# Attention items taken in pairs of heads, with GLA's levels in a new place on TensorE

## The chip, the cores and the metric

The kernel runs on one core of a Trainium2 chip. The metric is the device time of one execution in microseconds (us). The engines are TensorE (PE), VectorE (DVE), ScalarE (ACT), GpSimd (POOL) and SyncE (SP, which here issues the transfers); each works through its own list of instructions in order and waits on semaphores for the others.

## What is computed

One decoder layer for a prompt of 256 tokens and, beside it, eight sequences of eight new tokens with a past of 256. The layer is a half feed-forward, a token mixing, and a second half feed-forward, each with a layer norm. The token mixing has two parts side by side: gated linear attention (GLA, four heads of 128 keys and 256 values, with a state per sequence) and a sparse attention of 16 heads of 64 that share four key heads, in three branches (compressed blocks, selected blocks, window), weighted by gates. The core of the reference:

```python
def token_mixing(h, ...):
    log_a = log_sigmoid(ga @ w_gla_gate2 + b_gla_gate2) / GLA_TAU
    o_g, gla_s = gla_chunked(gq, gk, gv, log_a, gla_s0)          # decayed attention + state
    o_g = head_rms_norm(o_g, gla_norm_g) * silu(gr)
    q = rope(nq)
    o_c, p_c = cmp_attention(q, k_cmp, v_cmp, qpos)              # softmax over 15 blocks
    o_s = sel_attention(q, qpos, idx, ok, k_slc, v_slc, n_sel)   # softmax over past and own rows
    o_w = window_attention(q, qpos, k_win, v_win, kpos)          # the same over the window
    g = sigmoid(ng)
    o_n = g[..., 0:1] * o_c + g[..., 1:2] * o_s + g[..., 2:3] * o_w
    return concat([o_g, o_n]) @ w_out, cmp_rows, slc_rows, win_rows, gla_s
```

With these lengths all blocks are selected, so the selected and the window branch are plain softmax attention over all rows up to the query.

## The kernel before

The feed-forwards and the projections take most of the time. Between the input projection (`projection`) and the output projection (`mix_projection`) stands `mixing_stage`, the only function that the change touches. It turns and rotates the projected rows, compresses blocks, and then runs a loop of slots written out by hand, the same number on every engine; what each engine does in a slot, and in which order, is fixed by the order of the calls there, and semaphores tie the engines together.

The loop has 40 items: 32 heads of a half prompt (128 queries; first the half `qt` 0 with 128 keys a branch, "narrow", then `qt` 1 with 256, "wide") and 8 sequences (all heads of eight new tokens in one tile of 128 rows). `LAG` is 3: in slot i PE does the scores of item i (`scores`, L1218 to L1222, for a sequence L1233 to L1236), turns the weights of item i-3 (`turn`, L1260 to L1264) and multiplies item i-4 with its values (`outputs`, L1277 and L1279, for a sequence L1289 and L1291), and then a step of GLA. There are 44 slots.

For an item, VectorE masks the scores in PSUM (L1441; for a sequence it copies them out first, L1434, L1435) and finds their maxima (L1453, L1465 to L1467), ScalarE takes the exponentials and their sums (L1637, L1639), and VectorE multiplies the weights by gate over sum (L1444 to L1474), one item behind. ScalarE copies the turned weights (`take`, L1653 to L1658), the turned keys of the sequences (`take_keys`, L1646; PE turns these in `turn_keys`, L1245, in two parts) and the results (`out`, L1666, L1674).

GLA works in levels: level lv adds to the attention tile `att` what crosses a boundary of 2^lv tokens. VectorE takes differences of the running decay (`difference`, L1350, L1351) and the query product (`q_level`, L1357), ScalarE the exponentials (`decay`, L1586), GpSimd the key product (`k_level`, L1524), PE the scores (`gla_scores`, L1132 to L1141) into the banks 6 and 7, and VectorE merges them (`merge`, L1375). Odd slots hold a level, even ones a sequence's state: PE multiplies the old state with the queries (`inter`, L1150) and keys with values (L1157, rows 0 to 63), ScalarE copies `inter` out (L1610), VectorE updates the state (L1384, four operations). A level and a state take two slots, so GLA's levels fill slots 0 to 16; then come eight outputs (L1168 to L1171), the final state (L1196) and the squares of a norm (L1204). VectorE takes the reciprocals (L1420), ScalarE the roots (L1628), GpSimd scales by `norm_g` (L1553) and ends the norm behind the loop (L1555 to L1567).

SyncE stores a state when it is updated and loads that of two sequences on into the same buffer; it loads past keys and values two sequences ahead.

Of the kernel before, what the change touches and what calls it, by code (L numbers as in the profile page):

```python
# [27 lines left out]
ACT = mybir.ActivationFunctionType  # L28
# [6 lines left out]
P = 128  # L35
# [35 lines left out]
def constants():  # L71
# [32 lines left out]
    for b in range(NB):  # L104
        c[b * TS:(b + 1) * TS, K_SEQ + b] = 1.0
    return c
# [720 lines left out]
def mixing_stage(L, s):  # L827
# [3 lines left out]

    nc, A, O, bank, proj = L.nc, L.A, L.O, L.bank, L.proj
# [14 lines left out]
    k_tok = L.sb("k_tok", [P, 3, GH * P], scope=s)  # L847
# [4 lines left out]
    k_one = [L.sb(f"k_one{i}", [NS, GH * P], scope=s) for i in range(2)]  # L852
# [12 lines left out]
    S_cmp = [L.sb(f"scores_cmp{i}", [P, 16], scope=s) for i in range(2)]  # L865
    PR = L.sb("probs", [P, RING, 2 * GW + 16], scope=s)
    PT = [L.sb(f"probs_turned{i}", [P, 5, P], scope=s) for i in range(2)]
    stat = [L.sb(f"stat{i}", [P, 5, 3], scope=s) for i in range(RING)]
    k_cmp = L.sb("k_cmp", [P, NB + 1, 2, 16], scope=s)
    v_small = L.sb("v_small", [48, NB + 1, 256], scope=s)  # L870
# [8 lines left out]
    R = PR[:].rearrange("p i w -> p (i w)")[:, 0:2 * KV * P].rearrange("p (n k m) -> p n k m", n=2, k=KV)  # L879
    xc, xs = (x[:].rearrange("p a b -> p (a b)").rearrange("p (i t) -> p i t", i=2) for x in PT)  # L880
# [15 lines left out]
    seq = {FIRST + EVERY * b: b for b in range(NB)}  # L896
    at_item = {b: i for i, b in seq.items()}
    NI = len(items)
    SLOTS = NI + LAG + 1
    turns = []  # L900
    for i in range(SLOTS):
        for n in range(2):
            if i + 2 - n in seq:
                turns.append(("k", seq[i + 2 - n], n))
        if LAG <= i < NI + LAG:
            turns.append(("p", i - LAG, 0))
    turn_no = {x: n for n, x in enumerate(turns)}

# [7 lines left out]
    for step in range(1, 2 * LEVELS + 1):  # L916
        if step % 2:
            gjobs += [("score", (step + 1) // 2, j) for j in range(parts((step + 1) // 2))]
        else:
            gjobs += [("inter", step // 2 - 1), ("state", step // 2 - 1, 0), ("state", step // 2 - 1, 1)]  # L920
    O_STEP = 2 * LEVELS + 1
    P_STEP, MS_STEP = O_STEP + 4, O_STEP + 5
# [7 lines left out]
    def last_score(lv):  # L930
# [3 lines left out]
    diffed, made_e, made_q, made_k, q_in, k_made, squared, rooted, o_step, o_inverse = (  # L934
        L.sem("gla_" + x) for x in ("diff", "e", "q", "k", "q_in", "k_one", "squared", "root", "o_step",
                                    "o_inverse"))
# [12 lines left out]
    scored, masked, maxed, exped, summed, weighed, turned, taken, small_taken, out_ready, out_taken = (  # L949
        L.sem("att_" + x) for x in ("scored", "masked", "maxed", "exped", "summed", "weighed", "turned",  # L950
                                    "taken", "small_taken", "out_ready", "out_taken"))

    def width(i):
        return GW if i in seq else (items[i][3] + 1) * P
# [17 lines left out]
    with nc.Block() as block:  # L972
        @block.sync
        def _(sp):
# [52 lines left out]
            for i in range(SLOTS):  # L1027
                if i >= 3 and i % 2 and (i - 3) // 2 < NB:
                    store_state((i - 3) // 2)
                if i >= 4 and i % 2 == 0 and 2 <= i // 2 < NB:  # L1030
                    load_state(i // 2)
                if i == 5:
                    sp.wait_ge(kv_stored, 16 * (6 + 2 + NB))
                    sp.wait_ge(cleared, 3)
                    for g, what in ((0, "slc_s"), (1, "win_s")):
# [832 lines left out]
```

## Time and profile before

| | us |
|---|---|
| median of 3 runs | 2824.31 (2822.68 to 2824.48) |
| the profiled execution's own time | 2824.61 |
| its span in the profile | 2822.4 |
| PE busy | 2718.7 (96%) |
| VectorE busy | 1563.6 (55%) |
| ScalarE busy | 460.6 (16%) |
| GpSimd busy | 762.9 (27%) |
| first scores of the slot loop, from the start of the span | 1425.4 |
| end of its last outputs | 1684.2 |

The span is what the profiler recorded of one execution; its own time is that of the same execution as the runs are timed.
### The profile page before, as it was taken

Reading aid. Unit: us, or ns where it says so; the run is one execution under the profiler, and the core shown is the slowest. Engines: PE = TensorE matmul, PEld = TensorE weight load, DVE = VectorE, ACT = ScalarE, POOL = GpSimd, SP = SyncE. Lnnn points to the kernel's source line nnn. Section 1 sums busy time; section 2 is a strip of 40 time slices with the busy share of each in tenths; the row PEclk is TensorE's granted clock in tenths of the full one; section 3 lists DMA queues with packets and bytes.
Section 4 is the critical chain, followed back from the end, with each engine's and each line's share of the span. In section 5 each row is a group of like instructions: output and inputs, shape, how many; then the busy total and the mean of one; then the engine's idle time right before and its main releaser. Section 6 shows DMA issues by size and latency. Waiting matters only on the chain. (4 is left out here: it accounts for less than half of the span.)

```text
span 2822.4 us, 45319 instructions
## 1 busy us (share of the span) xinstructions
PE 2718.7 (96%) x17691; PEld 2606.0 (92%) x17691; DVE 1563.6 (55%) x1539; ACT 460.6 (16%) x1106; POOL 762.9 (27%) x564
## 2 busy tenths in 40 slices
PE   8999999999999999999799989899999999999997
PEld 7999999899999979999477769789999999999996
DVE  5555556455555665554355565565565565565555
ACT  2110001111000140000344560131100000000002
POOL 1331332133133630000211034443223313323352
PEclk9999999999999999999777999989999999999998
DMA  6555555455555435674322316435455455555552
GB/s 185 149 154 159 149 148 145 129 149 158 157 149 149 133 97 154 180 149 119 119 91 75 104 42 147 111 105 149 134 164 149 136 162 149 140 143 163 149 138 78
DMA packets 735573, 384.97 MB, mean 136 GB/s; under 512 B 65546, under 2 KB 729994, under 8 KB 735194
## 3 DMA queue, kind: packets, MB, share of 16 engines
q1 hardware_dynamic: 735386, 384.17, 49.7%
q8 instruction: 32, 0.52, 0.1%
q14 instruction: 27, 0.22, 0.0%
q10 hardware_dynamic: 128, 0.05, 0.0%
HBM read 372.24 MB, written 16.00 MB: 138 GB/s over the span
## 5 line engine op out<-in xcount | busy, mean ns | idle before, releaser
L316 PE MATMUL bank<-xh_before,wh_before 128*128 128x320 f32 x2112 | 657.6, 311 | 14.0 <-DVE wl_before L334 13.9
L317 PE MATMUL bank<-xl_before,wh_before 128*128 128x320 f32 x2112 | 656.1, 311 | 0.0
L318 PE MATMUL bank<-xh_before,wl_before 128*128 128x320 f32 x2112 | 655.8, 311 | 0.0
L316 PE MATMUL bank<-xh_after,wh_after 128*128 128x320 f32 x1664 | 521.4, 313 | 23.7 <-DVE wl_after L334 15.2
L332 DVE CAST wh_before<-raw 128x2048 fp32r<-128x2048 f32 (+1 forms) x196 | 219.9, 1122 | 579.8 <-PE bank L318 537.6
L317 PE MATMUL bank<-xl_after,wh_after 128*128 128x320 f32 x1664 | 518.4, 312 | 0.0
L318 PE MATMUL bank<-xh_after,wl_after 128*128 128x320 f32 x1664 | 518.3, 311 | 0.0
L334 DVE TENSOR_TENSOR wl_before<-raw,wh_before 128x2048 fp32r<-128x2048 f32 (+1 forms) x196 | 463.5, 2365 | 6.7
L332 DVE CAST wh_after<-raw 128x2048 fp32r<-128x2048 f32 (+1 forms) x168 | 184.9, 1101 | 437.2 <-PE bank L318 435.3
L316 PEld LDWEIGHTS bank<-xh_before,wh_before 128*128 128x128 f32 x2112 | 399.6, 189 | 15.8 <-issue 12.3
L334 DVE TENSOR_TENSOR wl_after<-raw,wh_after 128x2048 fp32r<-128x2048 f32 (+1 forms) x168 | 409.5, 2438 | 5.8
L317 PEld LDWEIGHTS bank<-xl_before,wh_before 128*128 128x128 f32 x2112 | 399.5, 189 | 0.4 <-issue 0.4
L318 PEld LDWEIGHTS bank<-xh_before,wl_before 128*128 128x128 f32 x2112 | 399.6, 189 | 0.0
L552 POOL TENSOR_TENSOR proj<-proj 128x320 f32<-128x320 f32 x88 | 126.5, 1438 | 893.8 <-ACT proj L537 893.8
L316 PEld LDWEIGHTS bank<-xh_after,wh_after 128*128 128x128 f32 x1664 | 315.5, 190 | 29.5 <-DVE wl_after L334 15.8
L317 PEld LDWEIGHTS bank<-xl_after,wh_after 128*128 128x128 f32 x1664 | 316.3, 190 | 0.0
L318 PEld LDWEIGHTS bank<-xh_after,wl_after 128*128 128x128 f32 x1664 | 316.1, 190 | 0.0
L316 PE MATMUL bank<-ffn_hh,wh_after 128*128 128x320 f32 x704 | 217.9, 310 | 0.9 <-POOL ffn_hl L557 0.9
L316 PE MATMUL bank<-ffn_hh,wh_before 128*128 128x320 f32 x704 | 217.9, 309 | 0.0
L318 PE MATMUL bank<-ffn_hh,wl_before 128*128 128x320 f32 x704 | 217.5, 309 | 0.0
L317 PE MATMUL bank<-ffn_hl,wh_after 128*128 128x320 f32 x704 | 217.5, 309 | 0.0
L317 PE MATMUL bank<-ffn_hl,wh_before 128*128 128x320 f32 x704 | 217.5, 309 | 0.0
(239 smaller groups left out, 3253.2 us busy)
## 6 DMA issues: line engine op xcount, KB each, us to landing
raw<-in_w_ffn_in SPq DMA_DIRECT2D x176, 1024.0 KB, 5.6
raw<-in_w_ffn_out SPq DMA_DIRECT2D x128, 704.0 KB, 4.9
raw<-in_w_in SPq DMA_DIRECT2D x36, 1024.0 KB, 5.5
raw<-in_w_in SPq DMA_DIRECT2D x16, 512.0 KB, 5.2
raw<-in_w_out SPq DMA_DIRECT2D x16, 512.0 KB, 4.4
raw<-in_w_out SPq DMA_DIRECT2D x64, 128.0 KB, 4.2
proj<-in_cache_cmp_kv SPq DMA_DIRECT2D x64, 64.0 KB, 2.4
raw<-in_state_gla SPq DMA_DIRECT2D x8, 512.0 KB, 3.5
```

Of the source, the lines that this page charges most:

```text
L316: pe.matmul(out, L.wh[a][:, w], hi[:, k], start=(k == 0), stop=False)
L317: pe.matmul(out, L.wh[a][:, w], lo[:, k], start=False, stop=False)
L318: last = pe.matmul(out, L.wl[a][:, w], hi[:, k], start=False, stop=(k == nk - 1))
L332: dve.tensor_copy(L.wh[a][:, 0:n], L.raw[a][:, 0:n]).then_inc(L.hi[a], 1)
L334: dve.tensor_tensor(L.wl[a][:, 0:n], L.raw[a][:, 0:n], L.wh[a][:, 0:n].bitcast(F32), ALU.subtract).then_inc(L.split[a], 1)
L552: pool.tensor_tensor(hid, gate, up, ALU.mult).then_inc(product, 1)
```

## The change

Items become units, 16 pairs of heads and 8 sequences, first the eight narrow pairs, then sequences and wide pairs in turn; there are 25 slots. The two heads of a pair share one key tile's two halves (rows 0 to 63 and 64 to 127), and PE alternates between them matmul by matmul; so it does between the two halves of a sequence's tile, and between the two state banks, for which the new keys and values are also held in rows 64 to 127 (`k_new`, `v_gla`). The compressed scores of both heads are one matmul with a tile that has zeros across (`k_pair`). Scores of unit i+1 are made in slot i, weights of unit i-1 are scaled, turned and multiplied there. VectorE does the maxima of unit i first, then the sums and the first head's scaling of unit i-1; GpSimd scales the second head. A wide pair is turned in two goes, one of each head, with the next scores between. Scores go round the banks 0, 1 and 5; outputs have bank 4 alone.

GLA takes one slot for a level and the state of the level before (`gla_level`, `gla_rest`), on PE behind the turning and the next scores. `q_level` moves from VectorE to GpSimd. The four last steps of the norm's root move from GpSimd, a head at a time, to VectorE, all heads at once; the two products behind them move from behind the loop into slots 16 to 19.

```diff
-    LAG, NV = 3, 2
-    RING = LAG + 1
+    NV, RING = 2, 2
...
-    items = [(p, a, g, qt) for qt in range(2) for p in range(2) for g in range(G) for a in range(2)]
-    FIRST, EVERY = 9, 4
-    for b in range(NB):
-        items.insert(FIRST + EVERY * b, None)
+    units = [("pair", p, g, 0) for p in range(2) for g in range(G)]
+    for n in range(8):
+        units += [("seq", n), ("pair", n // G, n % G, 1)]
+    NU = len(units)
+    SLOTS = NU + 1
...
+    ring, ring_at, last_user, frees = (0, 1, 5), {}, {}, {}
...
             for i in range(SLOTS):                                    # SyncE
-                if i >= 3 and i % 2 and (i - 3) // 2 < NB:
-                    store_state((i - 3) // 2)
-                if i >= 4 and i % 2 == 0 and 2 <= i // 2 < NB:
-                    load_state(i // 2)
+                if 2 <= i < 2 + NB:
+                    store_state(i - 2)
+                if 3 <= i < 3 + NB - 2:
+                    load_state(i - 1)
...
             def gla_state(b):                                         # PE
...
-                for j in range(2):
-                    to, made = claim(("state", b, j))
-                    for h in (2 * j, 2 * j + 1):
-                        mm = pe.matmul(to[:, h % 2 * DV:(h % 2 + 1) * DV], k_one[b % 2][:, h * P:(h + 1) * P],
-                                       v_gla[0:NS, 2, h * DV:(h + 1) * DV], start=True, stop=True)
-                    mm.then_inc(made, 1)
+                to = [claim(("state", b, j)) for j in range(2)]
+                for h in range(2):
+                    for j in range(2):
+                        r = slice(j * NS, (j + 1) * NS)
+                        mm = pe.matmul(to[j][0][:, h * DV:(h + 1) * DV], k_one[b % 2][r, h * P:(h + 1) * P],
+                                       v_gla[r, 2, (2 * j + h) * DV:(2 * j + h + 1) * DV], start=True, stop=True)
+                        if h:
+                            mm.then_inc(to[j][1], 1)
...
+                    for n in range(2):                                # scores of a pair
+                        for a in range(2):
+                            r = slice(a * HD, (a + 1) * HD)
+                            pe.matmul(main(i, a)[:, n], proj[r, T_NQ + 4 * p + g, qt * P:(qt + 1) * P],
+                                      proj[r, T_KV + 4 + 4 * n + p, 0:w], start=True, stop=True)
+                    if i:
+                        pe.wait_ge(masked, 2 * i)
+                    pe.matmul(small[:, 0:32], proj[:, T_NQ + 4 * p + g, qt * P:(qt + 1) * P],
+                              k_pair[:, p].rearrange("p a n -> p (a n)"), start=True, stop=True).then_inc(scored, 1)
...
+            scores(0)                                                 # PE's slots
             for i in range(SLOTS):
-                for n in range(2):
-                    if i + 2 - n in seq:
-                        turn_keys(seq[i + 2 - n], n)
-                if i < NI:
-                    scores(i)
-                if LAG <= i < NI + LAG:
-                    turn(i - LAG)
-                if i > LAG:
-                    outputs(i - LAG - 1)
-                gla_step(i)
+                if i >= 1:
+                    turn(i - 1, 0)
+                if i + 1 < NU:
+                    scores(i + 1)
+                if i >= 1 and goes(i - 1) == 2:
+                    turn(i - 1, 1)
+                gla_level(i)
+                gla_rest(i)
+                if seq(i + 2) is not None:
+                    turn_keys(seq(i + 2), 0)
+                if i >= 1:
+                    outputs(i - 1)
+                if seq(i + 2) is not None:
+                    turn_keys(seq(i + 2), 1)
...
             def gla_step(g):                                          # VectorE
+                if g <= LAST:
+                    merge(g)
+                    if g + 2 <= LAST:
+                        difference(g + 2)
                     if g:
-                        state(lv - 1)
...
+                        state(g - 1)
...
+                elif g == MS_STEP + 4:
+                    dve.wait_ge(o_inverse, GH)
+                    dve.tensor_tensor(all_t, all_var, all_r, ALU.mult).then_inc(o_step, 1)
...
             for i in range(SLOTS):                                    # VectorE's slots
-                if i <= NI:
-                    item(i)
+                if i < NU:
+                    maxima(i)
+                if i >= 1:
+                    weights(i - 1)
+                    scale(i - 1)
                 gla_step(i)
...
+            def scale(i):                                             # GpSimd
+                st, wd, w = stat[i % RING], width(i), PR[:, i % RING, 1]
+                pool.wait_ge(summed, 3 * i + 3)
+                pool.tensor_scalar(w[:, 0:wd], w[:, 0:wd], st[:, 3, 1, 1:2], None, ALU.mult)
+                pool.tensor_scalar(w[:, WIN:WIN + wd], w[:, WIN:WIN + wd], st[:, 3, 1, 2:3], None, ALU.mult)
+                pool.tensor_scalar(w[:, CMP:CMP + 16], w[:, CMP:CMP + 16], st[:, 3, 1, 0:1], None, ALU.mult
+                                   ).then_inc(weighed_pool, 1)
+
+            def levels(lv):
+                k_level(lv)
+                pool.tensor_tensor(halves(QL, lv)[0], halves(q, lv)[0], halves(D_[lv % 2], lv)[0], ALU.mult
+                                   ).then_inc(made_q, 1)
...
+                if i >= 1 and heads(i - 1) == 2:                      # GpSimd's slots
+                    scale(i - 1)
+                if i < LAST:
...
+                    levels(i + 1)
...
             for i in range(SLOTS):                                    # ScalarE's slots
+                if i < NU:
+                    exps(i, 0)
+                if i >= 1 and goes(i - 1) == 2:
+                    take(i - 1, 0)
+                if i < NU and heads(i) == 2:
+                    exps(i, 1)
+                if i >= 1:
+                    take(i - 1, goes(i - 1) - 1)
                 gla_step(i)
+                if seq(i + 2) is not None:
+                    take_keys(seq(i + 2), 0)
+                if i >= 1:
+                    out(i - 1)
+                if seq(i + 2) is not None:
+                    take_keys(seq(i + 2), 1)
```

## Rows read from the trace of the kernel before

**Rows 1.** Windows: busy time (count) by engine, granted clock, DMA share, GB/s.

```profile
core 0: us, PE busy (x) PEld busy (x) DVE busy (x) ACT busy (x) POOL busy (x), PEclk, DMA share, GB/s
1425.40:1434.80 9.40, 7.25 (x48) 6.67 (x48) 5.24 (x11) 2.67 (x9) 3.78 (x3) 0.82 0.06 13
1434.80:1558.90 124.10, 123.12 (x663) 99.12 (x662) 75.86 (x262) 51.85 (x189) 17.17 (x14) 0.71 0.25 78
1558.90:1684.20 125.30, 119.50 (x768) 94.02 (x767) 77.92 (x282) 74.97 (x263) 25.39 (x32) 0.95 0.18 60
```

**Rows 2.** Waits in the slot loop: us in total, times, longest.

```profile
DVE bank L1441 <- PE bank L1222: 25.7, 21, 5.1
...
PE bank L1260 <- ACT raw L1646: 2.5, 5, 0.7
```

**Rows 3.** Windows: one stretch of the slot loop.

```profile
1529.00:1555.90 26.90, 26.90 (x102) 20.22 (x101) 8.15 (x32) 6.31 (x23) 0.00 (x0) 0.50 0.15 49
```

**Rows 4.** Timeline of PE, levels and states: start, length, group.

```profile
1485.41 1.99 PE L1157 MATMUL bank<-v_gla,k_one 64*128 64x256 f32 x8
...
1491.10 2.05 PE L1141 MATMUL bank<-xT 128*128 128x128 f32 x16
1493.08 0.71 PE L1218 MATMUL bank<-proj 64*128 64x128 f32 x4
...
1493.85 0.44 PE L1260 MATMUL bank<-cst,probs 128*128 128x128 f32 x2
...
1494.32 0.65 PE L1277 MATMUL bank<-probs_turned,kv_tok 128*64 128x128 f32 x4
...
1495.26 0.39 PE L1150 MATMUL bank<-q_samples,raw 128*128 128x8 f32 x2
...
1504.92 3.65 PE L1141 MATMUL bank<-xT 128*128 128x128 f32 x16
...
1511.45 1.95 PE L1150 MATMUL bank<-q_samples,raw 128*128 128x8 f32 x16
```

**Rows 5.** Timeline of PE, states beside scores.

```profile
1453.26 2.12 PE L1157 MATMUL bank<-v_gla,k_one 64*128 64x256 f32 x5
1454.76 0.79 PE L1218 MATMUL bank<-proj 64*128 64x128 f32 x2
...
1456.59 0.47 PE L1260 MATMUL bank<-cst,probs 128*128 128x128 f32 x1
```

**Rows 6.** Timeline of PE, sequences near the end.

```profile
1643.43 0.65 PE L1233 MATMUL bank<-raw,proj 128*64 128x256 f32 x2
...
1646.39 1.00 PE L1289 MATMUL bank<-probs_turned,past_rows_v 128*128 128x64 f32 x8
...
1661.16 0.65 PE L1233 MATMUL bank<-raw,proj 128*64 128x256 f32 x2
```

**Rows 7.** Timeline of VectorE, one item.

```profile
1567.50 0.43 DVE L1441 TENSOR_TENSOR bank<-bank,cst 128x256 f32<-128x256 f32 x1 [1.21 <-PE bank L1222]
1567.84 0.16 DVE L1444 TENSOR_SCALAR stat<-stat 128x3 f32<-128x3 f32 x1
...
1569.06 0.28 DVE L1472 TENSOR_SCALAR probs<-probs,stat 128x128 f32<-128x128 f32 x1
```

**Rows 8.** Groups by line and shape, slot loop: busy us, mean ns, idle before.

```profile
L1384 DVE SCALAR_TENSOR_TENSOR raw<-raw,decay_samples,bank 128x256 f32<-128x256 f32 x32 | 13.9, 477 | 15.7 <-PE bank L1157 15.6
L1420 DVE RECIPROCAL proj<-proj 128x320 f32<-128x320 f32 x4 | 8.6, 2148 | 0.0
...
L1553 POOL TENSOR_SCALAR proj<-proj,norm_g 128x320 f32<-128x320 f32 x8 | 8.7, 1088 | 0.0
L1524 POOL TENSOR_TENSOR xT<-proj 128x512 f32<-128x512 f32 x5 | 6.3, 1265 | 64.0 <-PE bank L1141 26.6 <-ACT proj L1586 25.6 <-PE bank L1135 11.7
...
L1637 ACT ACTIVATE probs<-bank,stat 128x256 f32<-128x256 f32 x32 | 14.8, 465 | 1.3 <-DVE stat L1467 1.0
L1628 ACT ACT_TABLE_LOAD x1 | 1.3, 1283 | 0.0
```

**Rows 9.** The page's DMA issues: KB each, us to landing.

```profile
raw<-in_state_gla SPq DMA_DIRECT2D x8, 512.0 KB, 3.5
```

More of the change, by code:

```diff
@@ L889, in mixing_stage, with seq, heads, width @@
     NJ, EARLY = len(tjobs), 12
-    items = [(p, a, g, qt) for qt in range(2) for p in range(2) for g in range(G) for a in range(2)]
-    FIRST, EVERY = 9, 4
-    for b in range(NB):
-        items.insert(FIRST + EVERY * b, None)
[L896 to L899, printed above, removed]
+    units = [("pair", p, g, 0) for p in range(2) for g in range(G)]
+    for n in range(8):
+        units += [("seq", n), ("pair", n // G, n % G, 1)]
+    NU = len(units)
+    at_unit = {x[1]: i for i, x in enumerate(units) if x[0] == "seq"}
+    SLOTS = NU + 1
+    def seq(i):
+        return units[i][1] if 0 <= i < NU and units[i][0] == "seq" else None
+    def heads(i):
+        return 1 if units[i][0] == "seq" else 2
+    def width(i):
+        return GW if units[i][0] == "seq" else (units[i][3] + 1) * P
+    def goes(i):
+        return 2 if units[i][0] == "pair" and units[i][3] else 1
     turns = []
     for i in range(SLOTS):
-        for n in range(2):
-            if i + 2 - n in seq:
-                turns.append(("k", seq[i + 2 - n], n))
-        if LAG <= i < NI + LAG:
-            turns.append(("p", i - LAG, 0))
-    turn_no = {x: n for n, x in enumerate(turns)}
+        if i >= 1:
+            turns += [("p", i - 1, n) for n in range(goes(i - 1))]
+        if seq(i + 2) is not None:
+            turns += [("k", seq(i + 2), n) for n in range(2)]
+    pairs = [sum(heads(j) - 1 for j in range(i)) for i in range(NU + 1)]
+    turn_no = {x: n for n, x in enumerate(turns)}
+    exp_no = [0]
+    for i in range(NU):
+        exp_no.append(exp_no[-1] + 3 * heads(i))
+    ring, ring_at, last_user, frees = (0, 1, 5), {}, {}, {}
+    for i in range(NU):
+        for a in range(heads(i)):
+            r = ring[len(ring_at) % len(ring)]
+            ring_at[i, a], frees[i, a] = r, last_user.get(r, 0)
+            last_user[r] = exp_no[i] + 3 * a + 2
+    def main(i, a):
+        w = min(width(i), PAST)
+        return bank[ring_at[i, a]][:, 0:2 * w].rearrange("p (n k) -> p n k", n=2)
     LAST = LEVELS
@@ L915, in mixing_stage @@
     gjobs = [("turn", t) for t in range(3)] + [("score", 0, j) for j in range(3)]
[L916 to L922, printed above, removed]
+    for step in range(1, LEVELS + 1):
+        gjobs += [("score", step, j) for j in range(parts(step))]
+        gjobs += [("inter", step - 1), ("state", step - 1, 0), ("state", step - 1, 1)]
+    O_STEP, MS_STEP = LEVELS + 1, LEVELS + 4
     gjobs += [("o", n) for n in range(2 * GH)] + [("final", i) for i in range(2)] + [("ms", h) for h in range(GH)]
@@ L1198, in gla_step @@
                         mm.then_inc(made, 1)
-                elif g < MS_STEP + 2:
-                    for h in (2 * (g - MS_STEP), 2 * (g - MS_STEP) + 1):
+                elif g == MS_STEP:
+                    for h in range(GH):
                         pe.wait_ge(squared, h + 1)
@@ L1503, in _ @@
             dve.wait_ge(k_ready, 1)
-            dve.wait_ge(cleared, 3)
+            dve.wait_ge(cleared, 4)
+            rows = bank[0][:, 0:NQ * 2 * NC].rearrange("p (b k n) -> p b k n", b=NQ, k=2)
+            for a in range(2):
+                r = slice(a * HD, (a + 1) * HD)
+                dve.tensor_copy(k_pair[r, :, a, 0:NC], rows[r, NB])
             dve.tensor_copy(k_cmp[:, :, :, 0:NC],
@@ L1579, in take_tokens @@
                     to = v_gla if what == "v" else L.kv_tok
+                    if what == "v" and t == 2 and n == 1:
+                        act.activation(v_gla[NS:P, 2, 512:1024], b[0:rows, :], ACT.Copy)
                     act.activation(to[0:rows, t, n * 512:(n + 1) * 512], b[0:rows, :], ACT.Copy
```

483 lines of the change are left out of this document (241 added, 242 removed).

## The prediction

> **What bounds the kernel now.** I read the table of stretches first. The slot loop of the mixing stage runs from 1425.4 to 1684.2 us, 258.8 us, and PE is busy through almost all of it: 133.5 us with GLA's levels and states at a granted clock of 0.82 and then 0.71, and 125.3 us with GLA's output and the rest of attention at 0.95 [rows 1]. The table of waits says the same from the other side: VectorE's long wait is for the scores on PE, 25.7 us in total, while PE's own wait for a turned key came to 2.5 [rows 2]. So PE sets the pace: three items lie between a score and the turning of its weights, and nothing that another engine does for one head holds PE back.
>
> Last the clock beside what PE did. From 1529.0 to 1555.9 PE was busy without a gap and had half clock, 0.50 [rows 3]. The price of that: a level of 16 records takes 1.98 us at full clock, from its start to the next work's at 1493.08, and at half 3.5 (3.65 less what the last one trails) [rows 4]. I use these two, a ratio of 1.76, throughout.
>
> **What the change does to PE.** Two heads, or two halves of a sequence, now issue matmuls on different halves of the array. That such pairs overlap can be seen before: at half clock eight state matmuls (64 rows) and a neighbouring head's scores (the other 64 rows) took 3.33 us together, from 1453.26 to 1456.59 [rows 5]. One after the other, at full clock, the states take 1.92 (a group of 1.99 less its trail) and the scores 0.77 (1493.08 to 1493.85) [rows 4], at half clock 4.7 together. So halve the paired work: 16 narrow heads' scores at 0.77 and outputs at 0.94 (1494.32 to 1495.26) [rows 4]; for 16 wide heads, of twice the columns but not twice the fixed part, an estimate of 1.2 and 1.4; eight sequences' scores 2.35 (1643.43 to 1646.39, less a turning of 0.6) [rows 6]; eight states 1.92. That is (12.3 + 15.0 + 19.2 + 22.4 + 18.8 + 15.4) / 2 = 51 us less work at full clock. If PE stayed the bound, that would be the gain.
>
> **What it does to the order.** PE does not stay the bound. The lag falls from three to one, and GLA's level stands on PE behind the turning of the previous pair and behind the next scores. In slot i VectorE does the maxima of pair i, then the sums of pair i-1; GpSimd scales that pair's second head; PE turns it; next come the next scores, level i, `inter`, ScalarE's copy of it (both state banks are claimed at once, and one is `inter`'s), the state matmuls and VectorE's four state updates. Only behind these stand VectorE's next maxima. It is a ring through four engines, each link waiting for the one before.
>
> The links for levels 4 to 7, at full clock (in brackets with turning, scores and level at half):
> - Maxima of two narrow heads: two maskings at 0.34 from start to start [rows 7], two reductions of as many columns 0.33 each, four small operations with their waits: 1.95. The sums, three small ones each waiting for the last: 0.65.
> - GpSimd's scaling by a factor per partition at 128, 128 and 16 columns, which no row shows. The nearest is 1.09 us for 320 columns [rows 8]. From below, in proportion to the columns: 0.9. From above, each at that price: 3.3. I take 1.6, nearer the lower end, since two operations have 0.4 of the row's columns and one almost none. VectorE's own (0.28 for 128 columns) [rows 7] lies beside it.
> - The second head's turning 0.55 (0.9), next scores 0.9 (1.45), level 2.0 (3.5), the first two from the transposes and scores between 1493.08 and 1494.32 [rows 4].
> - `inter` 1.9 [rows 4], its copy 0.35 with the wait, states 1.0 (half of 1.92), four updates of 0.48 [rows 8]: 1.95.
>
> Together 12.85 (15.25). Levels 1 to 3 have a third part, 0.6 (1.05): 13.45 (16.3). Slot 0 is 12.0 (12.6), since its copies of turned keys stand on ScalarE behind two heads' exponentials; slot 8, with the last level and the first sequence, 12.3 (14.3). GLA's part is 12.0 + 3 x 13.45 + 4 x 12.85 + 12.3 = 116 us at full clock; in brackets 12.6 + 48.9 + 61 + 14.3 = 137. Which? From the previous outputs to the next turning PE now rests about 4 us in each slot, and before it had half clock without rest. I take the brackets: turning, scores and level at half, the rest full.
>
> The query product that moves to GpSimd is no link: about 1.3 for 512 columns [rows 8], behind each level, some 10 us before the next.
>
> By the Trainium skill (GPSIMD Engine Reference, § 4.1 Engine selection) GpSimd takes about twice VectorE's time with two inputs and is roughly at line rate with one. By that the scaling would cost what VectorE's does, 0.6, and eight slots would take 8 us off the sum; the 1.09 us for one input speaks against it.
>
> **The tail.** Wide pairs and sequences alternate. A round of two slots runs: the last sequence's result copied 0.9; the new one's exponentials 1.4 and the first head's turned weights 0.65, on ScalarE; the second head's turning 0.9; its copy 0.65; keys, outputs and keys on PE 0.6 + 1.45 + 0.7; key copy 0.65; exponentials of two wide heads 2.4 (per head twice 0.47, the rest small) [rows 8]; the sequence's turned weights 1.05; its outputs 2.75 (two groups, the first 1.00 long, each with a small one) [rows 6]. The sum is 14.1, say 14.2 with the waits. Before, one sequence and three heads took 17.7 (1643.43 to 1661.16) [rows 6]; less one head at 3.6 that is 14.1 too. So in the tail the ring gives nothing.
>
> Seven rounds 99.4, less 1.9 for the last, without keys; half a round before 6.1, the way into it 4.1, the last pair 4.6: 112.3. GLA's outputs, final state and squares add about 18.2 of PE, unchanged from before, of which 5 fall into gaps: 13.2. VectorE's four reciprocals of 2.15 [rows 8] and the Newton steps that come to it exceed its gaps by about 3. ScalarE's roots between two table loads of 1.28 [rows 8] add 4.1, which now stand in the ring. Sum 132.6; for the clock one microsecond a round, 7 (nothing to 18).
>
> **Sum.** 137 + 132.6 + 7 = 276.6 against 258.8: 17.8 us more. Outside the loop a small clearing and a few copies lie beside PE's work on the compressed rows; if that cover is gone, 2 us. SyncE now issues a state's load one slot ahead of its use, behind the previous state's store; it lands 3.5 us after issue [rows 9], twice that behind a store, and is needed some 8 us into the slot: hidden, with 1 us to spare. On 2824.6, the profiled execution's own time (0.3 above the median of the runs), that is 2842 us.
>
> **The rivals.** *Full clock, faster.* The ring is the same, but the paired matmuls keep PE at full clock. For it: 0.95 in the second part [rows 1]. Against it: the rest in each slot. Then 116 + 132.6 = 248.6, 10.2 less: 2814. It decides against my forecast once about 0.63 of the 28 us between the two is gone.
> *PE stays the bound.* 51 us less, and some 8 from the clock: 2766. This needs links of the ring to overlap, which their order on VectorE forbids. The Trainium skill (TensorEngine Tiling (Array Packing), § Theoretical Speedup) gives up to twice the speed where a dimension is 64 or less; the overlapped rows agree.
> *No change.* Part of the clock's price and a cheap scaling meet, within 5.6 us.
> *Half clock throughout GLA.* `inter` and the states slow down too: slots of 17.7 to 18.8, GLA 156, the tail some 20 more: 308.6, 2874. For it: 1529.0 to 1555.9 before.
> *The pairs do not overlap.* Scores in the ring cost 0.8 more, outputs 1.4; over the slots about 25 above my sum: 2867.
>
> **Chances.** My forecast 0.40 (its own range 2832 to 2855, by GpSimd's ends, -5.6 and +13.6, and the clock's), full clock 0.25, PE the bound 0.06, no change 0.15, half clock 0.09, no overlap 0.05. 0.2% of the time, 5.6 us, is about what a measurement of this kernel can tell from no change. So faster 0.31, same 0.15, slower 0.54. The range, 2800 to 2876, reaches from the full-clock case with the cheap scaling to the half-clock one.
>
> **What would show it.** Right: PE waits some 4 us in each early slot for a scaling; the level follows at half clock; 15 to 16 us from level to level; VectorE waits for the state matmuls; in the tail ScalarE has few gaps and rounds take 14. Wrong: 13 us from level to level at a clock of 1.0; GpSimd's scaling near 3 us; PE waiting for a state's load; a pair's scores one behind the other.

## The result, and the profile after

The changed kernel takes 2857.64 us (median of 4 runs, 2852.74 to 2861.94), the kernel before 2824.39 (2822.68 to 2825.4) beside it: a ratio of 1.0123, interval 1.0110 to 1.0136, slower by 33 us. In the experiments below, one of the ten executions of the last variant of "all three" (unfilled) took 4403 us at a granted clock of 0.588, and that variant's median is the one of the other nine.

| profiled execution, us | before | after |
|---|---|---|
| its own time | 2824.61 | 2852.74 |
| span | 2822.4 | 2851.0 |
| first scores of the slot loop | 1425.43 | 1419.37 |
| end of its last outputs | 1684.2 | 1715.97 |
| the loop | 258.8 | 296.6 |
| GpSimd busy | 762.9 | 805.1 |

The loop is 37.8 us longer. In this execution, the shortest of the four, the work ahead of the loop took 6.1 less and that behind it 3.2 less, which makes up the span's 28.6. The change hardly touches either: it adds some small copies ahead of the loop, where the last 45.4 us held as much work of PE as before (33.9 us busy against 33.8), and takes two of GpSimd's products out behind it.

The table of stretches, with the columns of [rows 1]: first GLA's part (slots 0 to 8) and the tail, then the two pieces that the experiments are compared by, from level 0 to the second sequence's scores and from there to the end.

```profile
core 0: us, PE busy (x) PEld busy (x) DVE busy (x) ACT busy (x) POOL busy (x), PEclk, DMA share, GB/s
1419.40:1565.80 146.40, 107.07 (x642) 83.95 (x643) 71.59 (x191) 48.43 (x180) 53.04 (x49) 0.67 0.19 58
1565.80:1715.90 150.10, 128.40 (x802) 97.85 (x802) 73.38 (x216) 70.73 (x243) 33.50 (x40) 0.73 0.18 60
...
1428.10:1567.30 139.20, 103.50 (x618) 80.88 (x618) 69.62 (x184) 46.18 (x171) 53.01 (x49) 0.66 0.20 60
...
1567.30:1715.90 148.60, 126.93 (x797) 96.83 (x796) 73.38 (x216) 69.65 (x237) 33.50 (x40) 0.73 0.18 59
```

Before, PE was busy for 123.1 of 124.1 us in the levels [rows 1]. Now it rests for 39 of GLA's 146 us, at a clock no higher than before (0.67), and the tail, which ran at 0.95, runs at 0.73. Who waits is seen in the waits of GLA's part (us in total, times, longest):

```profile
DVE xT L1414 <- PE bank L1167: 51.5, 16, 6.3
ACT inter L1677 <- PE bank L1176: 50.5, 8, 7.4
...
PE bank L1293 <- DVE probs L1522: 31.0, 9, 5.6
...
DVE raw L1423 <- PE bank L1184: 12.2, 6, 3.7
...
PEld bank L1293 <- POOL probs L1587: 4.1, 8, 0.6
```

In [rows 2] VectorE waited for scores, and PE for almost nothing. Now everybody waits in turn: PE's turning for the scaled weights (31.0), VectorE for the level (51.5) and the states (12.2), ScalarE for `inter`. One slot of the timeline (start, length, group; only the links of the ring and what runs beside them), from level 4 to level 5:

```profile
1490.20 2.94 PE L1167 MATMUL bank<-xT 128*128 128x128 f32 x16
...
1493.16 1.92 PE L1176 MATMUL bank<-q_samples,raw 128*128 128x8 f32 x16
...
1493.81 1.31 DVE L1396 TENSOR_TENSOR proj<-xT 128x512 f32<-128x512 f32 x1
1494.53 1.73 POOL L1592 TENSOR_TENSOR xT<-proj 128x512 f32<-128x512 f32 x1
1495.04 1.76 DVE L1397 TENSOR_TENSOR proj<-xT 128x512 f32<-128x512 f32 x1
1495.12 0.22 ACT L1677 ACTIVATE inter<-bank 128x64 f32<-128x64 f32 x1 [5.42 <-PE bank L1176]
1495.49 2.08 PE L1184 MATMUL bank<-v_gla,k_one 64*128 64x256 f32 x8 [0.41 <-ACT inter L1677]
...
1497.55 1.66 DVE L1423 SCALAR_TENSOR_TENSOR raw<-raw,decay_samples,bank 128x256 f32<-128x256 f32 x4 [0.75 <-PE bank L1184]
...
1499.12 0.76 DVE L1482 TENSOR_TENSOR bank<-bank,cst 128x256 f32<-128x256 f32 x2
...
1501.37 0.17 DVE L1505 TENSOR_SCALAR stat<-stat 128x6 f32<-128x6 f32 x1 [0.32 <-issue]
...
1502.00 0.28 DVE L1520 TENSOR_SCALAR probs<-probs,stat 128x128 f32<-128x128 f32 x1
1502.06 0.70 POOL L1585 TENSOR_SCALAR probs<-probs,stat 128x128 f32<-128x128 f32 x1 [4.31 <-DVE stat L1515]
...
1502.93 1.46 PE L1293 MATMUL bank<-cst,probs 128*128 128x128 f32 x4 [3.77 <-DVE probs L1522]
...
1503.31 0.33 POOL L1587 TENSOR_SCALAR probs<-probs,stat 128x16 f32<-128x16 f32 x1
...
1504.74 1.23 PE L1248 MATMUL bank<-proj 64*128 64x128 f32 x8
...
1506.34 1.41 PE L1167 MATMUL bank<-xT 128*128 128x128 f32 x5
```

From start to start: level 2.96, `inter` 1.96, copy 0.37, states 2.06, updates 1.57, maxima 2.25, sums 0.63, scaling 1.64 (to 1503.64), the rest of the turning 1.10, next scores 1.60. The sum, 16.14, is the whole slot. Four engines share the ring, and one of them at a time is at work on it.

The tail, one round of a sequence and a wide pair a line, the last line with the end:

```profile
1616.40:1630.80 14.40, 11.91 (x95) 8.86 (x94) 12.52 (x29) 11.30 (x32) 2.29 (x3) 0.88 0.65 240
1630.80:1649.10 18.30, 14.52 (x97) 10.68 (x96) 16.84 (x32) 9.46 (x38) 10.92 (x11) 0.72 0.22 66
1649.10:1669.10 20.00, 18.62 (x95) 13.81 (x94) 7.49 (x26) 8.20 (x31) 8.85 (x11) 0.50 0.15 46
1669.10:1685.70 16.60, 15.22 (x97) 11.47 (x96) 7.18 (x26) 7.90 (x30) 2.29 (x3) 0.68 0.10 33
1685.70:1715.90 30.20, 24.07 (x137) 18.27 (x136) 8.87 (x32) 11.99 (x48) 4.58 (x6) 0.57 0.00 1
```

A round takes 14.4 us at 0.88 and 20.0 at 0.50. The clock is not all of it: the round of 18.3 us has VectorE busy for 16.8 us, with two of the norm's reciprocals and further steps of the norm in it. What the clock is worth in the others is tried below.

### The profile page after: what moved, and what is told of

Its sections match the earlier page's. It is cut to its first block and busy times, and to the rows that moved or that the text cites. A ratio compares the mean times of both kernels' runs of the same rounds, so it can differ in the third digit from the quotient of the medians.

```text
span 2851.0 us, 45077 instructions
## 1 busy us (share of the span) xinstructions
PE 2698.4 (95%) x17659; PEld 2584.1 (91%) x17659; DVE 1550.1 (54%) x1393; ACT 450.9 (16%) x1068; POOL 805.1 (28%) x605
## 5 line engine op out<-in xcount | busy, mean ns | idle before, releaser
L317 PE MATMUL bank<-xh_after,wh_after 128*128 128x320 f32 x1664 | 521.7, 314 | 22.2 <-DVE wl_after L335 13.7
```

Of the source, the lines that this page charges most:

```text
L317: pe.matmul(out, L.wh[a][:, w], hi[:, k], start=(k == 0), stop=False)
```

## The experiments

My theory: two things make the loop longer, the ring of links in GLA's slots and PE's half clock, which follows from a PE that no longer has enough to do. Its rivals: the ring alone, or the clock alone. The runs change VectorE's or PE's order, or fill PE's rest with work that nothing reads, or both. Beside them the kernel before had medians of 2822.8 to 2823.6 us and single executions of 2815 to 2839, so a difference below some 5 us between two medians tells little; the pieces inside the loop tell more.

**Level first on PE:** the first two parts of levels 1 to 8 ahead of the turning; the third, in levels 1 to 3, stays.

```diff
...
+                if 1 <= i <= LAST:
+                    gla_scores(i, range(2))
                 if i >= 1:
                     turn(i - 1, 0)
                 if i + 1 < NU:
                     scores(i + 1)
...
-                gla_level(i)
+                if i == 0:
+                    gla_level(i)
+                elif i <= LAST:
+                    gla_scores(i, (2,))
                 gla_rest(i)
```

> The changed kernel, with the first two parts of GLA's levels 1 to 8 issued on PE ahead of the turning of the previous pair instead of behind the turning and the next scores; a third part stays behind them. Theory of the ring (a slot is the sum of the links PE, VectorE, GpSimd, ScalarE, one behind the other): the level runs while VectorE does maxima and sums and GpSimd scales, so its 2.0 us (full clock) to 3.5 us (half) leave each of eight slots: 16 to 28 us less than the changed kernel, 2830 to 2842 us, and about 13 us from level to level in place of 16.5. Theory of the clock (PE is slow, the order costs little): PE does the same work, the time stays within 6 us of 2857.

Measured: 2833.53 us, 24.1 less than the changed kernel. The two pieces:

```profile
1429.60:1546.00 116.40, 101.15 (x620) 80.15 (x618) 67.93 (x184) 46.33 (x171) 53.25 (x49) 0.69 0.24 72
...
1546.00:1696.20 150.20, 126.76 (x797) 95.33 (x796) 74.57 (x216) 69.78 (x237) 33.49 (x40) 0.73 0.18 59
```

From level 2 to level 7 the level's starts stand 12.5 to 13.1 us apart, as expected of the ring. (Level 1 now starts 4.1 us behind level 0, level 2 17.2 behind that, and the step to level 8 is 9.5.) The first piece is 22.8 us shorter than in the changed kernel at nearly the same clock (0.69 against 0.66). The tail is no shorter than before the edit (150.2 against 148.6). So the place of the level, a piece of PE's work that waits for no weight, was the dearest of the parts that were tried one by one.

**Maxima ahead of the state updates.**

```diff
                 if g <= LAST:
                     merge(g)
                     if g + 2 <= LAST:
                         difference(g + 2)
+                    if g + 1 < NU:
+                        maxima(g + 1)
                     if g:
                         state(g - 1)
...
             for i in range(SLOTS):
-                if i < NU:
+                if i < NU and (i == 0 or i > LAST + 1):
                     maxima(i)
```

> The changed kernel, with VectorE's maxima of the next pair ahead of the four state updates in slots 0 to 8, instead of behind them at the start of the next slot. Theory of the ring: one link, the maxima's 1.95 us, leaves each of eight or nine slots: 16 to 18 us less, about 2841 us, 14.5 us from level to level. Theory of the clock: no change beyond 6 us, since no work of PE is saved.

Measured: 2854.39 us, 3.3 less; 15.5 us from level to level on average, 0.9 less in place of 2. The ring loses a link, but VectorE's own list takes its place. The timeline of the slot at 1494:

```profile
1498.53 1.31 DVE L1396 TENSOR_TENSOR proj<-xT 128x512 f32<-128x512 f32 x1
...
1499.76 1.76 DVE L1397 TENSOR_TENSOR proj<-xT 128x512 f32<-128x512 f32 x1
1500.22 1.14 PE L1184 MATMUL bank<-v_gla,k_one 64*128 64x256 f32 x8 [0.41 <-ACT inter L1679]
...
1501.44 0.75 DVE L1484 TENSOR_TENSOR bank<-bank,cst 128x256 f32<-128x256 f32 x2
...
1503.28 1.65 DVE L1423 SCALAR_TENSOR_TENSOR raw<-raw,decay_samples,bank 128x256 f32<-128x256 f32 x4
```

The states are done at 1501.36 and their updates begin at 1503.28: from the second merge on VectorE goes through differences, maxima, updates, sums and scaling without a rest. Its wait for the states fell from 9.7 to 2.6 us over the levels 1 to 8. So 7.1 us was the rest that the maxima found to go into, less than half of the 16 expected.

**Weights early as well:** in the slots of the tail too VectorE does the maxima of pair i+1 and then the weights of pair i; the second part of the diff is GpSimd's.

```diff
+                    if g + 1 < NU:
+                        maxima(g + 1)
+                    weights(g)
+                    scale(g)
                     if g:
                         state(g - 1)
...
             for i in range(SLOTS):
-                if i >= 1 and heads(i - 1) == 2:
-                    scale(i - 1)
+                if i < NU and heads(i) == 2:
+                    scale(i)
```

> The changed kernel, with VectorE's maxima of pair i+1, the sums and the scaling of pair i and GpSimd's scaling of pair i all within slot i, ahead of the state updates, so that the turning in slot i+1 waits for no weight. Theory of the ring: maxima, sums and scaling, 4.2 us, leave the ring in the GLA slots, which take 10.5 to 12 us each; GLA's part falls by 35 to 45 us; the tail, which is a ring through ScalarE, gives little: 2812 to 2822 us, which is faster than before. Theory that VectorE's own work binds (some 9 us busy a slot): slots of 9.5 to 10.5. Theory of the clock alone: PE's rest of 4 us goes, the level falls from 3.5 to 2.0 us but the slot not under 13: 2825 to 2835 us.

Measured: 2839.25 us, 18.4 less, outside both ranges that were expected. The first line is the stretch from level 0 to level 8:

```profile
1430.30:1535.60 105.30, 91.51 (x559) 72.91 (x559) 56.89 (x166) 40.77 (x155) 44.47 (x49) 0.68 0.23 69
...
1548.00:1699.60 151.60, 130.27 (x797) 98.46 (x796) 72.97 (x216) 70.25 (x244) 31.46 (x40) 0.71 0.18 60
```

From level 1 on the turning waits for hardly a weight (1.0 us in all up to level 8), but slots are 10.9 to 15.3 us, not 10.5 to 12: PE is busy for 91.5 of 105.3 us, at 0.68. That the clock comes back when PE's rest goes was a miss: by PE's busy time the same work, mostly at half clock, nearly fills the slot by itself.

**PE's rest filled.** The added turnings stand where bank 3 is free and the weights are not there yet.

```diff
             def turn(i, go):
                 if turn_no["p", i, go]:
                     pe.wait_ge(taken, turn_no["p", i, go])
+                for n in range(0 if go else 18 if i < LAST else 4):
+                    pe.transpose(bank[3][:, 0:P], ident, ident)
```

> The changed kernel, with PE turning a constant block (a result that nothing reads) while it waits for the scaled weights: 18 turnings of 128 columns ahead of the turning in slots up to 8, about 3 us at full clock, and 4 in each slot behind. Nothing in the order of the other work changes. Theory that the clock carries the loss: PE no longer rests, keeps 2.4 GHz, a level takes 2.0 us, slots fall from 16.5 to 13 us and the tail's rounds to 14.2: 30 to 45 us less, 2812 to 2827 us. Theory of the ring with the clock as a smaller part: at most 10 us less, or more time where the turnings run at half clock (18 take 5 us then) and reach past the rest that they fill: 2847 to 2870 us.

Measured: 2838.58 us, 19.1 less.

```profile
1431.00:1558.20 127.20, 105.49 (x768) 86.28 (x766) 68.41 (x184) 46.05 (x170) 53.34 (x49) 0.84 0.22 66
...
1558.20:1698.60 140.40, 122.23 (x857) 94.86 (x856) 73.00 (x216) 69.80 (x239) 33.45 (x40) 0.83 0.19 63
```

Between the two theories: the clock rises to 0.84 and 0.83 in the two pieces, 12 us go from the first and 8 from the second, and five of the seven slots from level to level take 13.2 to 14.1, but the order's part remains.

**Only the tail filled,** with 8 turnings a slot (`0 if go else 0 if i < LAST else 8`).

> The changed kernel with its own order everywhere, and 8 filling turnings ahead of a turning in the later slots alone; none in slots up to 8. It prices the clock in the tail by itself. Theory that the tail's excess over the forecast (149 us for its last part against 104 to 112 at full clock) is PE's half clock: 13 to 20 us less than the changed kernel, 2838 to 2845 us, rounds of 14 to 18 us in place of 14 to 20. Theory that the tail is bound by ScalarE's order whatever the clock: no more than 5 us less, 2852 to 2857 us.

Measured: 2843.81 us, 13.8 less. The first piece (139.7 us at 0.68) is that of the changed kernel, the last one 14.7 us shorter; two of its rounds stand behind it:

```profile
1570.60:1704.50 133.90, 118.15 (x917) 92.61 (x916) 75.35 (x216) 69.93 (x237) 33.52 (x40) 0.92 0.20 66
...
1631.00:1649.50 18.50, 15.79 (x111) 12.11 (x110) 16.24 (x31) 9.19 (x35) 10.91 (x11) 0.78 0.24 70
1649.50:1664.90 15.40, 13.60 (x111) 10.25 (x110) 9.47 (x26) 8.58 (x31) 8.86 (x11) 0.93 0.16 46
```

The round of 20.0 us at 0.50 takes 15.4 at 0.93 here; the one with the norm's steps is no shorter (18.5 against 18.3). This is what the clock cost in the tail, less what the added turnings themselves took.

**Level first and rest filled,** both edits, with 14 turnings in slots up to 8 and 4, 8 or 12 behind.

> The changed kernel with GLA's level issued first on PE, as in the run with the level first, and with PE's rest ahead of a turning filled by 14 turnings of a constant block in slots up to 8 and by 4 in each later slot. The two runs that did one of the two each took 21 to 24 us off the loop of the changed kernel. Theory that the order of the ring and PE's half clock are two separate parts of the loss: the links at full clock without the level are maxima 1.95, sums 0.65, scaling 1.6, turning 0.55, scores 0.9, inter 1.9, copy 0.35, states 1.0, updates 1.95 = 10.9 us a slot; GLA's slots fall from 12.9 to about 11, the tail as in the run with the rest filled (137 us for its last part in place of 149): 2806 to 2816 us, faster than before. Theory that both took away the same wait (the rest that the filling needs is gone once the level stands there): no more than the better of the two, 2830 to 2840 us.

> As the run with the level first and the rest filled, but 8 turnings of the constant block in each later slot in place of 4. Theory that the tail's rest is longer than 4 turnings (a round of 14.2 us at full clock holds some 10 us of PE's work, so 2 us of rest a slot, 12 turnings at 0.165 us): the clock in the tail rises further, the tail takes 5 to 10 us less than with 4. Theory that the turning waits there for a copy that has already come: the added turnings lie on the path, 16 slots of 4 at 0.165 to 0.27 us, 10 to 17 us more.

> As the run with the level first and 14 and 8 filling turnings, with 12 in place of 8 in the later slots. Theory that PE still rests in the tail (its clock there was 0.91 with 8, 0.86 with 4): 0 to 5 us less, 2808 to 2813 us. Theory that the rest is full: 16 slots of 4 turnings at 0.165 us, 5 to 11 us more, 2819 to 2824 us.

Measured: 2824.64, 2813.23 and 2808.75 us, that is 33, 44 and 49 less than the changed kernel. The first lies between its two expected ranges (2806 to 2816 and 2830 to 2840); with 8 in place of 4 the last piece is 4.1 us shorter, where 5 to 10 had been expected. In the loop of the profiled executions the two causes add up: 21.2 us for the level first alone, 20.2 for the rest filled alone (18 and 4), 42.3 for both (14 and 4). The medians give less, 33.0 for both against 24.1 and 19.1, since the execution profiled with both was 7.6 us below its median; so how fully the two add up is not settled. Both together bring back the whole loss: 2824.64 against 2822.83 beside it. With 8 or 12 the kernel is faster than the one before: ratios of 0.9964 (0.9948 to 0.9979) and 0.9944 (0.9924 to 0.9964). Whether 12 is better than 8 these runs do not tell, since their ranges overlap (2804 to 2817 and 2807 to 2819). With 8:

```profile
1431.50:1538.70 107.20, 98.02 (x738) 82.63 (x738) 68.26 (x184) 45.93 (x170) 52.87 (x49) 0.84 0.27 79
...
1538.70:1673.20 134.50, 118.89 (x917) 93.98 (x916) 74.19 (x216) 69.89 (x239) 33.51 (x40) 0.91 0.20 65
```

**All three edits,** level first, weights early, rest filled (10 and 8); then with GpSimd's scaling behind the level's products in its list; then that without the filling.

```diff
-                if i < NU and heads(i) == 2:
-                    scale(i)
                 if i < LAST:
                     ...
                     levels(i + 1)
+                if i < NU and heads(i) == 2:
+                    scale(i)
```

> The changed kernel with the level first on PE, VectorE's maxima, sums and scalings ahead of the state updates, and filling turnings of 10 in slots up to 8 and 8 behind. In GLA's slots the scaling no longer releases the turning, and what is left is VectorE's own 9 us and the wait for a level's first part. Theory of the ring: about 10.5 us a slot, 2805 to 2815 us. Theory that PE at half clock is then the bound (in the run with the weights early PE was busy for 91.5 of 105.3 us at a granted clock of 0.68): 12 to 13 us a slot, the filling turnings come on top, 2830 to 2845 us.

> As the run with all three, but GpSimd's scaling of a pair stands behind the next level's key and query products in its queue, not ahead of them. In the run with all three, GpSimd waited 62.6 us for VectorE's sums in seven slots, and PE waited 28.6 us for key products that stood behind those scalings. Theory that this queue was what held it: PE's wait for key products goes, slots of 10.5 to 11.5 us in GLA's part, 4 a slot less: 2805 to 2818 us. Theory that the early maxima and sums on VectorE hold the states' updates, and with them the banks that a level needs: little gained, slots of 13 or more, 2830 to 2845 us.

> As the run before it in this list, without the filling turnings. Theory that the clock follows what PE rests, whatever the order: PE falls back to half clock in GLA's slots and the tail, slots of 12 to 13, the tail 149 us: 2825 to 2840 us. Theory that with the order mended PE rests so little that it keeps its clock: within 5 us of the filled one.

Measured: 2848.61, 2827.02 and 2827.61 us. The first is slower than either of its theories had it: GpSimd's scaling waited for VectorE, and the key products of the next level stood behind it:

```profile
POOL probs L1599 <- DVE stat L1528: 62.6, 7, 11.1
...
PE bank L1169 <- POOL xT L1606: 28.6, 7, 9.5
```

With the list turned round this wait is gone and 22 us with it. But the first piece, 110.0 us, is no shorter than with level first and filling alone (107.2), and the last piece is 10 longer:

```profile
1431.00:1541.00 110.00, 96.84 (x705) 82.06 (x706) 71.89 (x184) 45.50 (x171) 50.35 (x49) 0.81 0.26 77
...
1541.00:1685.90 144.90, 122.92 (x917) 97.08 (x916) 72.91 (x216) 69.69 (x237) 31.42 (x40) 0.88 0.19 61
```

In the tail VectorE waits there 54.6 us for scores in place of 23.8, and the sums now stand behind that wait. The expected 10.5 to 11.5 us a slot was a miss (12.2 from level 2 to level 7). The levels waited there for VectorE's state updates, as the second theory had it, but for 3.0 us in all; what else holds those slots was not settled. The unfilled one has clocks of 0.75 and 0.79 in the two pieces and is equal to the filled within what the runs can tell, so in this order the higher clock bought nothing that they show. In it PE waited once, for 4.1 us, for a state's load, which no slot of the changed kernel does.

**One head behind the other.**

```diff
-                    for n in range(2):
-                        for a in range(2):
+                    for a in range(2):
+                        for n in range(2):
                             r = slice(a * HD, (a + 1) * HD)
```

The same turn of loops was made in a sequence's scores, the outputs and the states.

> The changed kernel with the two heads' scores, outputs and states issued one head behind the other, so that no two neighbouring matmuls use different halves of the array; the same matmuls, the same waits. Theory that the pairs overlap and that this was worth what was reckoned: the scores in the ring cost 0.8 us more at full clock, outputs 1.4, states 0.9, half as much again at half clock: 25 to 45 us more than the changed kernel, 2880 to 2905 us. Theory that the ring hides it (PE waits for scalings anyway): in GLA's slots only scores and states count, 10 to 20 us: 2867 to 2878 us. Theory that they do not overlap in the changed kernel: no change, 2857 us.

Measured: 2861.24 us, 3.6 more, and the loop 298.7 in place of 296.6. All three theories had assumed that without alternation nothing overlaps. By the time alone the third, that the pairs do not overlap in the changed kernel, would have been right; the rows say otherwise. The first scores, the states of one slot and the outputs of one wide pair in this run:

```profile
1425.76 0.72 PE L1248 MATMUL bank<-proj 64*128 64x128 f32 x8 [0.55 <-issue]
...
1453.94 1.14 PE L1184 MATMUL bank<-v_gla,k_one 64*128 64x256 f32 x8 [0.41 <-ACT inter L1677]
...
1651.49 1.58 PE L1313 MATMUL bank<-probs_turned,kv_tok 128*64 128x128 f32 x16
```

and the same three in the changed kernel:

```profile
1419.37 0.71 PE L1248 MATMUL bank<-proj 64*128 64x128 f32 x8 [0.55 <-issue]
...
1480.64 1.13 PE L1184 MATMUL bank<-v_gla,k_one 64*128 64x256 f32 x8 [0.41 <-ACT inter L1677]
...
1627.30 1.09 PE L1313 MATMUL bank<-probs_turned,kv_tok 128*64 128x128 f32 x16
```

Before the change one wide head's outputs, half of those records, took as long:

```profile
1637.77 1.09 PE L1277 MATMUL bank<-probs_turned,kv_tok 128*64 128x128 f32 x8
```

With four records of one half ahead of four of the other they overlap all the same; with eight and eight about half of the gain is lost (1.58 between 1.09 and twice that; at half clock the outputs took 2.88 against 1.98). So this run did not price the overlap, only the alternation: nothing but the wide outputs needed it.

| run | median us | against the changed kernel | loop | level 0 to second sequence | from there to the end |
|---|---|---|---|---|---|
| changed kernel | 2857.64 | | 296.6 | 139.2 at 0.66 | 148.6 at 0.73 |
| level first | 2833.53 | -24.1 | 275.4 | 116.4 at 0.69 | 150.2 at 0.73 |
| maxima early | 2854.39 | -3.3 | 293.1 | 134.6 at 0.63 | 149.8 at 0.74 |
| weights early | 2839.25 | -18.4 | 277.9 | 117.7 at 0.67 | 151.6 at 0.71 |
| rest filled, 18 and 4 | 2838.58 | -19.1 | 276.4 | 127.2 at 0.84 | 140.4 at 0.83 |
| only the tail filled | 2843.81 | -13.8 | 282.4 | 139.7 at 0.68 | 133.9 at 0.92 |
| first, filled 14 and 4 | 2824.64 | -33.0 | 254.3 | 106.9 at 0.85 | 138.6 at 0.86 |
| first, filled 14 and 8 | 2813.23 | -44.4 | 250.4 | 107.2 at 0.84 | 134.5 at 0.91 |
| first, filled 14 and 12 | 2808.75 | -48.9 | 256.2 | 113.2 at 0.80 | 134.3 at 0.94 |
| all three | 2848.61 | -9.0 | 282.6 | 126.8 at 0.82 | 147.1 at 0.87 |
| all three, GpSimd's list turned | 2827.02 | -30.6 | 263.6 | 110.0 at 0.81 | 144.9 at 0.88 |
| the same, unfilled | 2827.61 | -30.0 | 262.4 | 110.9 at 0.75 | 142.7 at 0.79 |
| one head behind the other | 2861.24 | +3.6 | 298.7 | 136.9 at 0.70 | 153.1 at 0.75 |

The last three columns are those of one profiled execution of each, the second is the median of all; the two can differ by several us.

## Why the prediction was right, and where it was short

The forecast was 2842 us with the ring as its cause; the time was 2857.64. The sign and the cause hold; the size is short by 15.6 us in the medians, 2.6 beyond the forecast's own range of 2832 to 2855, and by 20.0 in the loop (276.6 against 296.6). Step by step:

- **PE does not stay the bound.** Right. PE rests for 39 us in GLA's part and waits 31.0 for scaled weights, 3.4 us a time, some 4 as foreseen; the rival in which PE stays the bound is out.
- **The ring.** Right in its links and their order, and shown by the level that left it: some 13 us a slot from level 2 to level 7, where 13 was expected. The slots took 16.8 us in levels 1 to 3 (16.3 reckoned) and 16.2 in levels 4 to 7 (15.25). In the slot shown the states are the link that was mis-sized, 2.06 against 1.0, since there they ran at half clock too (in two of the eight slots); the maxima were 0.3 longer, turning and next scores 0.35; the level was 0.5 and the updates 0.4 shorter. GLA's part came to 146.4 in place of 137: 5.2 of the 9.4 us lie in these seven slots, the rest in slots 0 and 8.
- **GpSimd's scaling,** which no row showed: 1.6 taken, 1.64 measured (0.70, 0.60, 0.33).
- **The query product on GpSimd is no link.** Right for the ring, but not free: VectorE's two differences of 512 columns took 1.05 and 1.32 on average beside it, where before they took 0.68. That is 1.0 us of VectorE's rest in each slot that has them, and so a part of why the early maxima gave 3 us, not 16; how large a part was not tried.
- **A round of the tail, 14.2.** About right at full clock: 15.0 and 13.7 at a clock of 1.00 in two rounds with only the tail filled (from 1616.0 and 1664.9), and 14.4 at 0.88 in the changed kernel.
- **"For the clock one microsecond a round, 7 (nothing to 18)".** This is the mis-sized term. The tail took 150.1 us; less the 132.6 of the sum that is 17.5, the upper end of what was allowed for. I took the 0.95 of [rows 1] as a sign that the tail keeps its clock, while the ring through ScalarE, which I had in the same sum, makes PE rest there too. Only the tail filled gives 13.8 us back at 0.92, which shows the clock's part; the some 3 us that are left were not traced.
- **State loads hidden, with 1 us to spare.** Right: PE waits for none in the changed kernel, and when slots became some 4 us shorter loads came late, one of them by 4.1 us.
- **Outside the loop,** 2 us at most: in the profiled execution it was 9.2 less, which no run here explains; the other three executions were 4.3 to 9.2 longer.
- **The rivals.** Full clock (2814): the clock did not come back by itself; in the orders tried without filling it was 0.63 to 0.75 in the first piece. No overlap (2867), the nearest in time: out, eight records of two heads take the 0.71 that four of one head took in [rows 4]. Half clock throughout GLA (2874): its dearer tail came, of its dearer states two in eight. No run brought back the lag of three with the pairs kept, so what the pairs are worth by themselves stays open.

What I could have seen: the level needs nothing that the ring makes in the same slot. Its place ahead of the turning takes it off the ring, and the sum of the links said so: 24 of the 33 us by the run.

## What to carry to other kernels

Before a lag between engines is cut, add up one turn of the shortest loop through their lists, and put every piece of work that waits for nothing in that loop ahead of the link that waits. Price each matmul of such a loop at both levels of TensorE's clock, in every stage where the loop makes it rest, not only where it was slow before. When a link is taken out, look at once for the next longest way round: here VectorE's own list, GpSimd's list, and a load that had had one microsecond to spare.

## What the runs showed of the hardware

- **Work that nothing reads made the kernel faster.** With 8 turnings of a constant block a slot, 128 in all, the last piece went from 148.6 us at a granted clock of 0.73 to 133.9 at 0.92, and the whole kernel's median fell by 13.8. It does not always pay: with all three edits the filled and the unfilled kernel are equal (2827.02 and 2827.61) at different clocks. A PE that rests little is no guarantee: with the weights early it was busy for 91.5 of the 105.3 us from level 0 to level 8, at 0.68.
- **Matmuls on different halves of the array overlap without alternation,** for four records and four (0.72 against 0.71 us), only in part for eight and eight (1.58 against 1.09). The Trainium skill (TensorEngine Tiling (Array Packing), § Key Properties) says that tiles operate independently and can load weights and multiply in parallel; the traces agree, and add how far ahead that reached here.
- **VectorE and GpSimd slow each other down.** The differences of 512 columns, 0.68 us before the change, took 1.31 and 1.76 beside GpSimd's products in the slot shown, and where VectorE's two kept their 0.68 each, GpSimd's product, begun 0.2 us ahead of them by the record, took 2.62 in place of 1.27 (at 1482.86 in the run with the maxima early). The Trainium skill (SBUF — State Buffer, § SBUF: two separate sides) describes a pair of ports that the two share, held for a whole instruction, which an operation of VectorE with two inputs in SBUF takes; the rows of the slot shown agree; why GpSimd gave way in the other, though begun first by the record, is not shown. Scalings with one input were slowed too: GpSimd's of 16 columns took 0.33 in the slot shown and 1.11 in the tail, at 1638.84, beside VectorE's products.
